# Loading x already transposed, and turning eight blocks of exponentials a tile in place of sixteen

**Profile.** One profiled execution on the slowest core, in us unless ns is written; L12 is line 12 of the kernel. 1 busy time (PEld: TensorE's weight loads), 2 busy tenths in 40 slices (PEclk: granted clock), 3 DMA queues, 4 the chain that ended last, 5 costly groups with the idle time before them and its releaser, 6 DMA issues.

```text
span 822.9 us, 11675 instructions
## 1 busy us (share of the span) xinstructions
PE 747.6 (91%) x4323; PEld 365.6 (44%) x4323; DVE 396.3 (48%) x1079; ACT 226.1 (27%) x549; POOL 219.2 (27%) x258
## 2 busy tenths in 40 slices
PE   6899999679999998999999915999999999999866
PEld 3666666436666664555555511323223232233322
DVE  0555655646284674567665563233333333222258
ACT  2756676511415235312111200111111111111123
POOL 1001100010111211122332257455544454431111
PEclk9999999778999998999999956999999999999978
DMA  9300120040101001577321766899999999999387
GB/s 326 142 27 26 41 103 1 5 157 1 40 18 58 0 1 51 211 268 298 127 78 52 272 256 200 334 409 421 410 416 412 417 414 415 417 414 406 139 335 283
DMA packets 32168, 172.78 MB, mean 210 GB/s; under 512 B 8915, under 2 KB 10123, under 8 KB 21850
## 3 DMA queue, kind: packets, MB, share of 16 engines
q1 hardware_dynamic: 21954, 153.30, 46.9%
q0 software_dynamic: 9632, 17.39, 5.8%
q10 hardware_dynamic: 528, 1.36, 0.5%
HBM read 154.90 MB, written 27.50 MB: 222 GB/s over the span
## 4 chain that ended last, share of the span: by engine, by line
PE 79%; DVE 8%; issue 5%; DMA 3%; ACT 3%; POOL 0%; DVEq 0%; SPq 0%; ACTq 0%; POOLq 0%
PE PS L1910 21%; PE PS L1926 10%; PE PS L1624 7%; PE PS L1761 6%; PE PS L1769 6%; PE PS L1745 4%; PE PS L1736 4%; PE PS L1625 3%; PE PS L1653 2%; PE PS L1725 2%; PE PS L1609 2%; DMA BIG<-ypair 2%; PE PS L1809 1%; PE PS L1640 1%; PE PS L1947 1%
## 5 line engine op out<-in xcount | busy, mean ns | idle before, releaser
L1910 PE MATMUL PS<-BIG,RD 128*32 128x512 f32 x1536 | 172.6, 602 | 22.5 <-DVE RD L1522 21.0
L1910 PEld LDWEIGHTS PS<-BIG,RD 128*32 128x32 f32 x1536 | 48.6, 111 | 128.9 <-issue 128.9
L759 POOL DMA_INDIRECT RD<-xtab,rot x96 | 96.8, 1008 | 30.3 <-issue 29.4
L1926 PE MATMUL PS<-BIG,RD 128*32 128x512 f32 x672 | 86.8, 592 | 0.0
L1500 DVE SCALAR_TENSOR_TENSOR RD<-RD,PS 128x256 f32<-128x256 f32 x25 | 10.5, 421 | 129.4 <-ACT RD L1001 129.4
L1624 PE MATMUL PS<-BIG 128*128 128x512 f32 x128 | 66.8, 604 | 3.8 <-DMA BIG<-in_wqkv 2.2
L1001 ACT ACTIVATE RD<-PS 128x256 f32<-128x256 f32 x25 | 9.6, 385 | 194.5 <-PE PS L1910 188.0
L783 POOL DMA_INDIRECT ypair<-RD,pids x25 | 25.9, 1034 | 131.1 <-DVE RD L1516 116.5
L1745 PE MATMUL PS<-BIG 128*128 128x344 f32 x192 | 58.8, 468 | 0.0
L1761 PE MATMUL PS<-BIG 128*128 128x512 f32 x128 | 58.2, 598 | 0.0
L1769 PE MATMUL PS<-BIG 128*128 128x512 f32 x128 | 57.7, 595 | 0.0
(11 more groups left out here) (293 smaller groups left out, 1051.8 us busy)
## 6 DMA issues: line engine op xcount, KB each, us to landing
BIG<-in_wexp SPq DMA_DIRECT2D x33, 2048.0 KB, 19.7
BIG<-in_wexp SPq DMA_DIRECT2D x29, 1024.0 KB, 23.6
BIG<-ypair SPq DMA_DIRECT2D x8, 1024.0 KB, 8.9
xin<-in_x SPq DMA_DIRECT2D x13, 512.0 KB, 4.0
BIG<-in_wxy SPq DMA_DIRECT2D x4, 1024.0 KB, 4.7
xin<-in_wexp SPq DMA_DIRECT2D x4, 1024.0 KB
BIG<-x2d SPq DMA_DIRECT2D x1, 4096.0 KB
out_y<-RD SPq DMA_DIRECT2D x8, 512.0 KB, 3.7
```

What stands on the lines that cost most here:

```text
L759: pool.indirect_dma_start(xg[:, p3, j * CHUNK_D:(j + 1) * CHUNK_D], None, xtab.rearrange("t (q e) -> (t q) e", q=NQ), bass.IndirectOffsetO ...
L1910: o = MM(PS[own, 2 + p2, :], xgT[:, p2, at:at + STRIP], wgu[expert(n, j) % NG][:, k * 512:(k + 1) * 512], start=(k == 0), stop=(k == KD - 1))
L1926: o = MM(PS[own, 5 + half, :], hT[:, p2, k, own], wdn[expert(n, j) % ND][:, at:at + 512], start=(k == 0), stop=(k == KF - 1))
```

**Starting point.**

| what | us |
|---|---|
| time, median of 3 runs | 826.24 (826.08 to 828.62) |
| the profiled execution's own time | 825.75 |
| span of the profiled execution | 822.9 |
| TensorE busy | 747.6 (91% of the span) |
| VectorE busy | 396.3 (48%) |
| ScalarE busy | 226.1 (27%) |
| GpSimd busy | 219.2 (27%) |

**Task.**

```python
def rmsnorm(x, g):
    y = xf * lax.rsqrt(jnp.mean(xf * xf, axis=-1, keepdims=True) + EPS)
    return (y * g.astype(jnp.float32)).astype(x.dtype)

u = rmsnorm(x, ln_g) @ w_in            # D_MODEL 1024; q 8 heads of 64, k and v 2 heads, then xl, yg
...
def sink_attention(q, k, v, qpos, kpos, sinks):      # per block of 128 queries, 256 keys
    s = jnp.einsum('bnqkgd,bnskd->bnkgqs', q, k).astype(jnp.float32) * (HEAD_DIM ** -0.5)
    dq = qpos[:, :, None] - kpos[:, None, :]
    mask = (kpos[:, None, :] >= 0) & (dq >= 0) & (dq < WINDOW)         # WINDOW = 128
    s = jnp.where(mask[None, :, None, None], s, NEG_INF)
    m = jnp.maximum(jnp.max(s, axis=-1, keepdims=True), sink)
    p = jnp.exp(s - m)
    p = p / (jnp.sum(p, axis=-1, keepdims=True) + jnp.exp(sink - m))
    return jnp.einsum('bnkgqs,bnskd->bnqkgd', p.astype(v.dtype), v)
```

**Modification.** x also comes from the host as channels by tokens (`xT`); it is loaded in five pieces straight into `xT_all`, and ScalarE scales it there, two tiles at a time from the third on. The rows of x are still loaded, for the squares. In a block of queries, the keys of the block before count for a query only where their column is above its row, and those of the own block only where it isn't, so VectorE adds the two halves of a head's exponentials and normalises the sum. Eight blocks are turned; ScalarE copies them out, and VectorE multiplies the copy by a strict triangle (`lower`) to have the earlier half by itself. The product with v becomes v(own) times the sum, plus (v(before) - v(own)) times the earlier half, with the difference made by GpSimd. The masks are stored once instead of twice.

```diff
--- before.py
+++ after.py
@@ -60,6 +60,8 @@
 NG = 6
 ND = 7
 NX = 3
+XCUT = [0, P, 2 * P, 4 * P, 6 * P, TOKENS]
+XPART = [0, 1, 2, 2, 3, 3, 4, 4, 4]
 NO = 3
 HALF = D_MODEL // 2
 GUW = KD * 2 * D_EXPERT
...
+            def load_xT(c):
+                own = slice(XCUT[c], XCUT[c + 1])
+                sp.dma_start(xT_all[:, :, own], a["xT"][:, :, own]).then_inc(xT_in[c], 16)
+
+            def load_wqkv(i):
+                sp.dma_start(wqkv[:, 2 * i:2 * i + 2, :], a["wqkv"][:, 2 * i:2 * i + 2, :]).then_inc(wqkv_in[i], 16)
+
+            sp.dma_start(g1[:, :], a["g1"]).then_inc(g1_in, 16)
+            load_xT(0)
+            load_wqkv(0)
             load_x(0, 0, P, x_in)
+            for i in range(1, 4):
+                load_wqkv(i)
+            load_xT(1)
             sp.dma_start(cst[:, 0:K_MASK], a["cst"][:, 0:K_MASK]).then_inc(id_in, 16)
-            sp.dma_start(g1[:, :], a["g1"]).then_inc(g1_in, 16)
-            for i in range(4):
-                sp.dma_start(wqkv[:, 2 * i:2 * i + 2, :], a["wqkv"][:, 2 * i:2 * i + 2, :]).then_inc(wqkv_in[i], 16)
             load_x(1, 1, P, x_in)
             sp.dma_start(cst[:, K_MASK:], a["cst"][:, K_MASK:]).then_inc(cst_in, 16)
+            for c in range(2, 5):
+                load_xT(c)
             sp.dma_start(sinkb[:, :], a["sinks"].partition_broadcast(P)).then_inc(sinks_in, 16)
...
             for t in range(2, NT):
-                sp.wait_ge(xT_ps, 2 * t - 2)
                 sp.wait_ge(x_sq, t - 1)
                 load_x(t, t % 2, P if t < NPT else NDEC, x_in)
...
             rstd(0)
             rstd(1)
+            def v_step(b):
+                pool.wait_ge(v_ok, b + 1)
+                if b >= 2:
+                    pool.wait_ge(o_ps, b - 1)
+                nc.gpsimd.tensor_tensor(vd[:, b % 2, :], v_all[:, b, :], v_all[:, b + 1, :], ALU.subtract).then_inc(vd_ok, 1)
+
             for t in range(1, NT):
+                v_step(t - 1)
                 if t + 1 < NT:
                     rstd(t + 1)
                 sum_squares(t - 1)
...
-            def evict_x(t, half):
-                act.wait_ge(xT_ps, 2 * t + 1 + half)
-                for k in range(4 * half, 4 * half + 4):
-                    o = A(xT_all[:, k, t * P:(t + 1) * P], PS[:, 6 if half else 7, (k % 4) * P:(k % 4 + 1) * P], ACT.Copy,
-                          scale=g1[:, k:k + 1])
-                o.then_inc(xs_ok, 1)
+            def scale_x(c):
+                act.wait_ge(xT_in[c], 16)
+                for k in range(KD):
+                    xk = xT_all[:, k, XCUT[c]:XCUT[c + 1]]
+                    o = A(xk, xk, ACT.Copy, scale=g1[:, k:k + 1])
+                    if k % 4 == 3:
+                        o.then_inc(xs_ok, 1)
 
             def softmax(b):
...
             square_x(0)
+            scale_x(1)
             evict_qkv(0)
-            evict_x(1, 0)
-            evict_x(1, 1)
             square_x(1)
             evict_q(0)
             for t in range(1, NT):
                 b = t - 1
                 if t + 1 < NT:
                     square_x(t + 1)
-                    evict_x(t + 1, 0)
-                    evict_x(t + 1, 1)
+                    if XPART[t + 1] > XPART[t]:
+                        scale_x(XPART[t + 1])
                 softmax(b)
                 evict_qkv(t)
-                for q in (0, 2, 3):
-                    act.wait_ge(pt_ps, 2 * b + 1 + q // 2)
-                    A(PT[:, q, :], PS[:, q, :], ACT.Copy).then_inc(pta_ok, 1)
+                for lo in range(2):
+                    act.wait_ge(pt_ps, 2 * b + 1 + lo)
+                    A(PT[:, lo, :], PS[:, 2 * lo, :], ACT.Copy).then_inc(pta_ok, 1)
                 evict_q(t)
                 act.wait_ge(o_ps, b + 1)
                 if b >= 2:
@@ -1066,7 +1090,7 @@
                 V.tensor_scalar(varx[:, t:t + 1], ssx[:, t:t + 1], 1.0 / D_MODEL, EPS, ALU.mult, ALU.add).then_inc(x_var, 1)
 
             def maxima(b):
-                kind = K_MASK + (512 if b else 0)
+                kind = K_MASK + (256 if b else 0)
                 mask = cst[:, kind:kind + 256]
                 for n, q in enumerate((0, 2, 1, 3)):
                     if n % 2 == 0:
@@ -1085,16 +1109,19 @@
                     dve.wait_ge(es_ok, b + 1)
                 dve.wait_ge(exp_ok, 8 * b + 4 * lo + 4)
                 V.tensor_tensor(den[:, hs], rs[:, hs], es[:, hs], ALU.add).then_inc(dve_done, dq.up())
+                e2 = E[:, 2 * lo:2 * lo + 2, :].rearrange("q a (i two c) -> q (a i) two c", i=2, two=2)
+                V.tensor_tensor(e2[:, :, 1, :], e2[:, :, 0, :], e2[:, :, 1, :], ALU.add).then_inc(dve_done, dq.up())
                 dve.wait_ge(dve_done, dq.now())
                 V.reciprocal(rinv[:, hs], den[:, hs]).then_inc(dve_done, dq.up())
...
                 dve.wait_ge(dve_done, dq.now())
                 for h in range(4 * lo, 4 * lo + 4):
-                    e = E[:, h // 2, (h % 2) * 256:(h % 2 + 1) * 256]
+                    e = E[:, h // 2, (h % 2) * 256 + P:(h % 2 + 1) * 256]
                     V.tensor_scalar(e, e, rinv[:, h:h + 1], None, ALU.mult).then_inc(en_ok, 1)
 
-            def evict_pt(b, q):
-                dve.wait_ge(pt_ps, 2 * b + 1 + q // 2)
-                V.tensor_copy(PT[:, q, :], PS[:, q, :]).then_inc(ptd_ok, 1)
+            def mask_pt(b, lo):
+                dve.wait_ge(pta_ok, 2 * b + lo + 1)
+                V.tensor_tensor(PT[:, 2 + lo, :].rearrange("q (a c) -> q a c", a=4), PT[:, lo, :].rearrange("q (a c) -> q a c", a=4),
+                                lower.rearrange("q (o c) -> q o c", o=1).to_broadcast([P, 4, P]), ALU.mult).then_inc(ptd_ok, 1)
 
             for t in range(NT):
                 b = t - 1
@@ -1106,7 +1133,8 @@
                         variance(t + 1)
                     normalise(b, 0)
                     normalise(b, 1)
-                    evict_pt(b, 1)
+                    mask_pt(b, 0)
+                    mask_pt(b, 1)
                 dve.wait_ge(u_ok, t + 1)
                 uv = u_sb.rearrange("q (h c) -> q h c", c=32)
                 V.tensor_tensor(t1.rearrange("q (h c) -> q h c", c=32), uv, trig(t, 0), ALU.mult).then_inc(dve_done, dq.up())
@@ -1588,18 +1616,6 @@
         def _(pe):
             MM, TR = nc.tensor.matmul, nc.tensor.transpose
 
-            def turn_x(t, half):
-                if t >= 1 and half == 0:
-                    pe.wait_ge(x_in[t % 2], 16 * (t // 2 + 1))
-                if t == 1:
-                    pe.wait_ge(xs_ok, 2)
-                if t >= 3 and half == 1:
-                    pe.wait_ge(attn_ok, t - 2)
-                    pe.wait_ge(sqa_ok, t - 2)
-                for k in range(4 * half, 4 * half + 4):
-                    o = TR(PS[:, 6 if half else 7, (k % 4) * P:(k % 4 + 1) * P], xin[:, t % 2, k * P:(k + 1) * P], ident)
-                o.then_inc(xT_ps, 1)
-
             def scores(b):
                 pe.wait_ge(qT_ok, b + 1)
                 pe.wait_ge(kT_ok, b + 1)
@@ -1616,7 +1632,7 @@
                     pe.wait_ge(v_ok, t)
                 for k in ks:
                     if k % 4 == 0:
-                        pe.wait_ge(xs_ok, 2 * t + 1 + k // 4)
+                        pe.wait_ge(xs_ok, 2 * XPART[t] + 1 + k // 4)
                     if t == 0 and k % 2 == 0:
                         pe.wait_ge(wqkv_in[k // 2], 16)
                     if t < NPT:
@@ -1635,50 +1651,40 @@
                     for k in range(4):
                         h = 4 * lo + k
                         pe.wait_ge(en_ok, 8 * b + h + 1)
-                        for kk in range(2):
-                            at = (h % 2) * 256 + kk * P
-                            o = TR(PS[:, 2 * lo + kk, k * P:(k + 1) * P], E[:, h // 2, at:at + P], ident)
+                        at = (h % 2) * 256 + P
+                        o = TR(PS[:, 2 * lo, k * P:(k + 1) * P], E[:, h // 2, at:at + P], ident)
                     o.then_inc(pt_ps, 1)
 
             def values(b):
-                pe.wait_ge(pta_ok, 3 * b + 3)
-                pe.wait_ge(ptd_ok, b + 1)
-                pe.wait_ge(xs_ok, 2 * min(b + 2, NT - 1) + 2)
+                pe.wait_ge(pta_ok, 2 * b + 2)
+                pe.wait_ge(vd_ok, b + 1)
                 if b >= 1:
                     pe.wait_ge(attn_ok, b)
                     pe.wait_ge(sqa_ok, b)
                 pe.wait_ge(v_ok, b + 1)
-                for kk in range(2):
-                    for lo in range(2):
-                        o = MM(PS[64 * lo:64 * lo + 64, 6, :], v_all[:, b + kk, 64 * lo:64 * lo + 64], PT[:, 2 * lo + kk, :],
-                               start=(kk == 0), stop=(kk == 1))
+                for lo in range(2):
+                    MM(PS[64 * lo:64 * lo + 64, 6, :], v_all[:, b + 1, 64 * lo:64 * lo + 64], PT[:, lo, :], start=True, stop=False)
+                for lo in range(2):
+                    pe.wait_ge(ptd_ok, 2 * b + lo + 1)
+                    o = MM(PS[64 * lo:64 * lo + 64, 6, :], vd[:, b % 2, 64 * lo:64 * lo + 64], PT[:, 2 + lo, :], start=False, stop=True)
```

(46 more changed lines are left out.)

**Effect.** Slower: a run takes 2.0% more time than it did.

The change made the kernel slower: 843.53 us, median of 4 runs (841.78 to 845.35), against 827.43 us for the kernel before in the same runs (826.08 to 829.25). The ratio is 1.0203, 95% interval 1.017 to 1.0236. The forecast was 840 us.

What follows compares the result with a forecast made beforehand. The prediction took TensorE to bound the attention stage only just, with a second round of waits, through the exponentials, as long. Sum: 826 + 12 (late loads) + 3 (longer round) - 1 (returned) = 840 us, range 828 to 850.

Steps and rivals of the forecast that it cites:

- The start: Start of the attention stage: sinks and third row tile of x land about 12 us later behind the added transposed x.
- TensorE's 15 us: Attention stage, eight tiles: fewer turns of x and of exponentials would save some 15 us if TensorE alone decided; it doesn't.
- The longer ring: Steady attention tiles: VectorE's sums of halves and two masking products ahead of the rotary steps add 0.4 us a tile, +3 us.
- The weak step: Attention tile: the under 0.2 us between last rotary step and turn of q and k read as the exponentials' round's slack.
- the ring of the forecast: Attention tile: scores, maxima, exponentials, normalisation, turns, eviction, rotary, turn of q and k, values, next maxima; slack under 0.2 us.
- The 1 us returned: First attention tile: worked earlier, then waits; about 1 us comes back since its projection is then already done.
- The strongest way to the other side: Attention stage: late loads land in time, slack is kept, the whole 15 us goes, 811 us; chance of faster 0.18.

**Why the prediction was right.**

The change was forecast to make the kernel slower, 840 us with a range of 828 to 850, and it took 843.53 us against 827.43. Two losses of like size caused it, and each was shown by undoing it alone. First, all of the transposed x, 4.2 MB, stood ahead of the sinks and of the third row tile of x on the one load queue, and the first exponentials began at 44.42 us instead of 32.44; with the order of the loads mended alone the kernel took 833.22 us, 1.0068 of the kernel before instead of 1.0203. Second, VectorE's two masking products stood ahead of the rotary steps, so that a steady tile took 18.01 us instead of 17.42; with the masks moved behind these steps alone the kernel took 829.73 us, 1.0039 of the kernel before. With both mended it took 820.47 us, 0.9928 (0.9897 to 0.9959). Against the kernel before, the start is the larger loss, because TensorE's shorter work pays for part of what the masks cost.

Below, a ring is a round of waits from one tile's work back to the same work of the next tile, and a turn is a 128x128 transposition on TensorE.

- **The start, forecast at 12 us: right in size and cause.** It was worked out from 4.0 MB more (4.2 less the 0.2 of the smaller masks) at the 324 GB/s of the first stretch. The sinks landed 11.4 us later and the row tile 11.7; the exponentials began 12.0 later. With those two loads put ahead of the later pieces of x, and the same bytes, they began at 32.64 us.
- **TensorE's 15 us not gained: right.** TensorE's busy time fell by 9.5 us only, as some of its work ran at a lower granted clock (0.66 on average from 20 to 40 us, 1.00 before), and in each steady tile it then waited about 1.36 us ahead of the turn of q and k.
- **The longer ring, forecast at +0.4 us a tile and +3 us in all: right in direction, too small.** It was +0.59 us a tile over six tiles, 3.55 us, and another 3.33 us in the ninth tile, which had no term of its own: 6.9 us for the 3 forecast. With the masks behind the rotary steps and nothing else changed, a tile took 16.36 us and the ninth 16.06.
- **The weak step: which ring has the slack of 0.2 us.** The forecast gave it to the ring through maxima, exponentials and normalisation. In the kernel before, VectorE, done with normalising, stood idle for 0.97 us until TensorE had finished the projection and the first turns; so that ring had about 1.1 us of slack, and the 0.17 us were those of another. This other ring goes from the scores through the six projection steps on TensorE, ScalarE's copies of the projection and of the turned blocks, the masks and the rotary steps. It is the one that bound the changed kernel, at 18.0 us: the chain of waits has no exponential in its steady tiles, and when the halves were added and masked but x was still turned by TensorE, for 1.02 us between the scores and the projection, a tile took 18.84 us. The ring of the forecast grew by about 1.5 us, not 0.4, to some 17.8 us, just short of the other. So the forecast left its ring too little slack and let it grow too little. The two errors cancelled, and its +0.4 us came out near the +0.59 measured: in part luck. In part not, since both rings share the joint that the forecast named, two masks that wait for ScalarE's copies and stand ahead of the rotary steps.
- **The ninth tile: not foreseen.** Its chain goes through the exponentials, in both kernels. TensorE, busy for 2.61 us of 6.00 ahead of four products with v, was granted a clock of 0.57 in them; they took 3.50 us where they had taken 1.89. The other 1.7 us are the longer way over the sums, the last turns, the copy and the mask. The Trainium skill, TensorE: Matmul & The Clock Gate, Part 1, says that the clock follows how busy the array has been of late; the granted clock of 0.57 here agrees.
- **The 1 us returned: there, but spent again.** With x loaded transposed and nothing done to the exponentials, they began 12.15 us later than before and the second turn of q and k only 10.82 us later, so 1.3 us came back. With the masks late it was 10.86 us. In the changed kernel it was 12.13: the masks, which already stand in that tile, took the gain. Whether it came back for the reason given, a projection already done, was not tested apart.
- **The strongest way to the other side (loads in time and the ring's slack kept, 811 us): its conditions are roughly what the two repairs made.** The kernel then took 820.47 us. It did not reach 811, for the most part because a ring through the exponentials holds a tile at 16.35 us, where TensorE's savings alone would have allowed 17.42 - 1.9 = 15.5, an estimate.

By the end of the attention stage the losses add up to 12.13 + 3.55 + 3.33 = 19.0 us, and the medians differ by 16.1. The stages behind, which are alike in all seven kernels, took 646.0 to 653.3 us in one profiled execution of each, so a difference of 3 us lies within what that part varies. The forecast's sum was 14 us.

**What to carry to other kernels.**

When loads are added to a queue that is full at the start, list what stands behind them and which engine's first instruction waits for it: 4 KB of sinks behind 3.2 MB came 9 us late, VectorE, ScalarE and TensorE waited, and with the order mended no other loss of that size took its place. An engine that is busy all the time need not be the only bound; before taking work from it, follow every ring of waits through one tile and see what slack each has. A short gap between two instructions does not say which ring it belongs to; look for the wait on each ring that ended last. A product put ahead of what another engine waits for lengthens every tile once its ring has only 0.2 us of slack. Where work is added for a later consumer, put it behind whatever feeds an earlier one.

**What the runs showed of the hardware.**

- The transposed pieces of two tiles, in rows of 1 KB, came more slowly than the weights ahead of them. The view of the loads of the kernel after, its first 32 us in 40 slices (GB/s; the long even stretch is theirs, by their place in the queue):

```profile
GB/s 0 0 5 101 241 365 348 223 253 368 429 412 430 430 422 430 422 438 410 312 307 335 384 433 413 357 358 348 348 348 348 348 349 352 358 360 320 297 360 410
```

  348 GB/s against 412 to 438 in the slices of the weights, whose rows have 6 KB. What of the difference is due to the length of the rows was not tested.
- VectorE's product of 128x512 out of SBUF with a 128x128 operand repeated four times took 690 ns on average in the kernel after, within 1% of its plain sum of 128x512 (684 ns).
- The four turns of q and k, the same instructions each time, took 0.60 us in the first seven tiles of the kernel before, where TensorE ran into them without a gap, and 0.65 to 0.66 us in the second to seventh tile of the kernel after, behind a wait of 1.2 to 1.4 us. Why was not looked into.
